# Memory tiles on the weights' queue, an early batch of exponentials, and attention outputs transposed by DMA

**Profile.** The page is one execution under the profiler, slowest core; times in us unless marked ns, Lnnn a source line. Parts: engine busy times, 40 slices in busy tenths (PEclk is TensorE's granted clock), DMA queues, the critical chain, the costliest instruction groups (busy, mean ns, idle before and its releaser), DMA issues.

```text
span 550.2 us, 11750 instructions; the slowest of 8 cores (547.0 to 550.2 us)
## 1 busy us (share of the span) xinstructions
PE 502.4 (91%) x3224; PEld 245.2 (45%) x3224; DVE 356.1 (65%) x990; ACT 337.1 (61%) x578; POOL 158.8 (29%) x257
## 2 busy tenths in 40 slices
PE   1788798898999999999999999999999999998874
PEld 1344363443454444544454445444454445443331
DVE  2341743567656876688557855687668857776685
ACT  4152615677567767776677756786678755685522
POOL 3630610223313421234223431342123412332131
PEclk9999979799999999999999999999999999998999
DMA  7999994341654444445542574344434342222234
GB/s 184 155 244 214 220 228 100 97 128 43 172 103 114 134 135 135 116 135 136 134 134 61 123 175 104 97 136 134 135 117 135 96 95 78 79 77 77 78 120 187
DMA packets 43121, 71.09 MB, mean 129 GB/s; under 512 B 27953, under 2 KB 28081, under 8 KB 42162
## 3 DMA queue, kind: packets, MB, share of 16 engines
q1 hardware_dynamic: 41042, 59.34, 38.2%
q0 software_dynamic: 2016, 11.01, 11.0%
HBM read 56.18 MB, written 16.78 MB: 133 GB/s over the span
## 4 chain that ended last, share of the span: by engine, by line
PE 71%; DVE 8%; issue 7%; ACT 5%; DMA 4%; POOL 3%; SPq 1%; DVEq 0%; POOLq 0%; ACTq 0%
PE bk L325 34%; PE bk L493 16%; PE bk L332 8%; PE bk L341 3%; PE bk L419 2%; DMA sb_gpost<-gpost 2%; DVE sb_vhat L812 2%; DVE sb_xs L770 1%; ACT sb_junk L596 1%; POOL sb_rs L1039 1%; DMA sb_xa<-x 1%; DVE sb_tO L886 1%; PE bk L462 1%; PE bk L408 1%; PE bk L471 1%
## 5 line engine op out<-in xcount | busy, mean ns | idle before, releaser
L325 PE MATMUL bk<-sb_hT,sb_win_bf 128*128 128x512 bf16 x1088 | 260.4, 385 | 4.0 <-DVE sb_hT L780 3.2
L325 PEld LDWEIGHTS bk<-sb_hT,sb_win_bf 128*128 128x128 bf16 x1088 | 101.0, 99 | 113.3 <-issue 14.1
L493 PE MATMUL bk<-sb_wout_bf,sb_yT 128*128 128x512 bf16 x512 | 121.8, 381 | 7.4 <-DVE sb_tO L886 5.5
L1047 POOL TENSOR_TENSOR sb_yT<-sb_tA,sb_gu 128x512 bf16<-128x512 f32 x32 | 50.2, 1570 | 91.8 <-DVE sb_tA L831 80.5
L493 PEld LDWEIGHTS bk<-sb_wout_bf,sb_yT 128*128 128x128 bf16 x512 | 47.2, 98 | 66.2 <-issue 15.8
L886 DVE TENSOR_TENSOR sb_tO<-bk,sb_gpost 128x512 f32<-128x512 f32 x64 | 43.9, 686 | 45.2 <-ACT sb_junk L675 43.0
L675 ACT ACTIVATE sb_junk<-bk 128x512 bf16<-128x512 f32 x64 | 38.2, 597 | 52.8 <-PE bk L493 49.6
L332 PE MATMUL bk<-sb_win_bf,sb_hT 128*128 128x512 bf16 x256 | 60.1, 380 | 0.0
L892 DVE SCALAR_TENSOR_TENSOR sb_xd<-sb_tO,sb_r,sb_xd 128x1024 f32<-128x1024 f32 x32 | 41.1, 1284 | 13.9 <-POOL sb_r L1059 10.7
L841 DVE TENSOR_TENSOR sb_E<-sb_E,sb_EBT 128x512 bf16<-128x512 f32 (+1 forms) x64 | 44.8, 741 | 0.1
L831 DVE SCALAR_TENSOR_TENSOR sb_tA<-bk,sb_vgcol,sb_biasA 128x128 f32<-128x128 f32 x128 | 36.0, 343 | 7.4 <-PE bk L431 7.4
(11 more groups left out here) (85 smaller groups left out, 586.5 us busy)
## 6 DMA issues: line engine op xcount, KB each, us to landing
sb_xd<-x SPq DMA_DIRECT2D x32, 512.0 KB, 4.1
out<-sb_xd SPq DMA_DIRECT2D x32, 512.0 KB, 2.9
sb_xa<-x SPq DMA_DIRECT2D x28, 512.0 KB, 5.0
sb_win_bf<-win POOLq DMA_DIRECT2D x4, 1024.0 KB, 27.0
sb_xa<-x POOLq DMA_DIRECT2D x4, 512.0 KB, 16.2
sb_xa<-mem SPq DMA_DIRECT2D x4, 512.0 KB, 18.5
sb_wout_bf<-wout POOLq DMA_DIRECT2D x2, 1024.0 KB, 17.3
sb_wmem_bf<-wmem POOLq DMA_DIRECT2D x1, 1024.0 KB, 23.2
```

What stands on the lines that cost most here:

```text
L325: r = q.matmul(out=o[:], lhsT=win_cols(k, col, P), rhs=hT[s % 2][:, k, :], start=(k == 0), stop=(k == 7))
L493: r = q.matmul(out=o[:], lhsT=yT[n % 3][:, k, :], rhs=wout_bf[half][:, k, :], start=(k == 0), stop=(k == 7))
L1047: q.tensor_tensor(out=yT[n % 3][:, 0:4, :], in0=tA[n % 2][:].rearrange("p (g c) -> p g c", g=4), in1=gu[s % 2][:, :, t * P:(t + 1) * P], o ...
```

**Old kernel.**

| What | Before |
|---|---|
| Time, median of 3 runs | 550.92 us |
| Profiled execution: time, span of its slowest core | 551.76 us, 550.2 us |
| TensorE busy over the span | 502.4 us (91%) |
| TensorE busy, 160 to 260, 260 to 360, 360 to 460 us | 99.43, 99.37, 99.24 us of 100 |
| TensorE busy, 60 to 80 and 100 to 120 us | 15.89 and 17.29 us of 20, granted clock 0.83 in both |
| DMA share, 20 to 80 us; 160 to 260 us | 0.98 to 1.03; 0.45 |
| VectorE, ScalarE busy, 160 to 260 us | 74.16, 72.74 us of 100 |

**Reference program.**

```python
h = rms_norm(x, pre_norm_g)
a_u, a_v, sq, sk, sv, mq, z = split(h @ w_in)          # 512 512 256 128 128 256 1024 columns
y_a = chunked_spatial_gating(gelu(a_u), gelu(a_v), v_norm_g, v_norm_b, w_spatial, b_spatial)  # chunks of 128
y_b = sliding_window_attention(sq, sk, sv, attn_sinks, rel_bias)   # window 128, 4 q heads, 2 kv heads of 64
mk, mv = split(rms_norm(mem, mem_norm_g) @ w_mem_kv)               # 256 memory tokens
y_c = memory_cross_attention(mq, mk, mv)                           # 4 heads of 64
y = concat(y_a, y_b, y_c) * silu(z)
x = x + rms_norm(y @ w_out, post_norm_g)
```

**Change tried.** In the prologue the memory tiles are loaded by GpSimd's queue, between `win` pieces 3 and 4, and no longer by SyncE's; their transposes on TensorE stand ahead of the four v groups of block 0. The exponentials of tiles 0 and 1 of the window and all of block 0's memory exponentials form one batch ahead of the steps. The masks are loaded as one copy and broadcast, and the spatial bias comes as a ready 128x512 tile in place of a one-row fp32 matmul. SyncE's small loads wait until six tiles are normalised.

In the steps, for tiles 0 to 28, `y_transposes` is gone from TensorE: SyncE issues a transposing DMA from `ybc` into `yT`, ahead of that step's `transpose_x`; `y_out` gates `yT` in place, and stands behind `out_scale(k, 1)`, where it stood ahead of `vhat_out`. The last three tiles keep TensorE's transposes.

```diff
+Y_DMA = LAST + 1
     def sync(q):
+        def transpose_y(n):
+            q.wait_ge(v_pvs, n + 1)
+            q.wait_ge(v_pvm, n + 1)
+            if n >= 3:
+                q.wait_ge(p_out, 2 * (n - 2))
+            q.dma_start(out=yT[n % 3][:, 4:8, :], in_=ybc[:], transpose=True).then_inc(d_y[n % 2], 16)
...
+        q.wait_ge(v_xs, 6)
         q.dma_start(out=gmem[:], in_=gmem_d).then_inc(d_gmem, 16)
-        for i in range(4):
-            load_xa(q, 8 + i, mem_d[i * P:(i + 1) * P, :])
...
+            if k < Y_DMA:
+                transpose_y(k + 1)
             if n is not None:
                 transpose_x(n)
     def tensor(q):
...
-            if n:
+            if n > Y_DMA + 1:
                 q.wait_ge(v_ctr, n)
+            elif n:
+                q.wait_ge(v_pvs, n)
...
-            q.matmul(out=bk[B_D][:], lhsT=ones_f, rhs=wsm, start=True, stop=True)
-            q.matmul(out=bk[B_S1][:], lhsT=ones_f[0:1, :], rhs=bsrow, start=True, stop=True).then_inc(p_bias, 1)
+            q.matmul(out=bk[B_D][:], lhsT=ones_f, rhs=wsm, start=True, stop=True).then_inc(p_bias, 1)
...
-        for j in G_V:
+        for i, j in enumerate(G_V):
+            transposes(8 + i)
             project(0, j)
         project(0, G_SV)
-        project(0, G_Z[4])
-        project(0, G_Z[5])
-        transposes(8)
-        transposes(9)
-        project(0, G_Z[6])
-        transposes(10)
-        project(0, G_Z[7])
-        transposes(11)
+        for c in range(4, 8):
+            project(0, G_Z[c])
+        spatial_bias()
         mem_kv(0)
         mem_kv(1)
-        project(0, G_Z[0])
-        project(0, G_Z[1])
+        for c in range(4):
+            project(0, G_Z[c])
         window_logits(0)
-        project(0, G_Z[2])
+        project(1, G_V[0])
         mem_logits(0, 0)
-        project(0, G_Z[3])
         mem_logits(0, 1)
-        spatial_bias()
-        project(1, G_V[0])
         for k in range(-1, LAST + 1):
...
-            y_transposes(n)
     def scalar(q):
...
-        window_exp(0, 0)
-        window_exp(0, 1)
+        for c in range(4):
+            project(0, G_Z[c])
+        for kv in range(2):
+            window_exp(0, kv)
         mem_exp(0, 0)
         mem_exp(0, 1)
-        project(0, G_Z[2])
-        project(0, G_Z[3])
+        for kv in range(2):
+            window_exp(1, kv)
+        mem_exp(0, 2)
+        mem_exp(0, 3)
         project(1, G_V[0])
     def vector(q):
         def y_out(n):
-            q.wait_ge(p_ctr, n + 1)
             q.wait_ge(a_pj, pos(s, G_Z[7]) + 1)
-            if n >= 3:
+            if n <= Y_DMA:
+                q.wait_ge(d_y[n % 2], y_count(n))
+                v = yT[n % 3][:, 4:8, :]
+            else:
+                q.wait_ge(p_ctr, n - Y_DMA)
                 q.wait_ge(p_out, 2 * (n - 2))
-            v = bk[B_S1][:, 0:256].bitcast(BF16).rearrange("p (k c) -> p k c", k=4)
+                v = bk[B_S1][:, 0:256].bitcast(BF16).rearrange("p (k c) -> p k c", k=4)
...
             gate_z_of(g[0:3])
-            y_out(n)
             for i in v_tiles(g[0:3]):
                 vhat_out(i)
             gate_z_of(last)
             if k >= 0:
                 out_scale(k, 1)
+            y_out(n)
+            if k >= 0:
                 finish(k)
     def gpsimd(q):
...
         load_win(3)
-        load_win(4)
...
-        load_win(5)
         for ja in range(4, 8):
             rms(ja)
+        for i in range(4):
+            load_xa(q, 8 + i, mem_d[i * P:(i + 1) * P, :])
+        load_win(4)
+        load_win(5)
         q.dma_start(out=wmem_bf[:].rearrange("p k c -> p (k c)"), in_=wmem_d).then_inc(d_wmem, 16)
         load_win(6)
+        for ja in range(8, 12):
+            rms(ja)
         for n in range(4):
             rstd(n)
-        for ja in range(8, 12):
-            rms(ja)
```

More of the change, by code:

```diff
@@ L105, in build_program @@
     wsT_d = din("wsT", [P, 512])
-    cmask_d = din("cmask", [P, 512])
-    bsrow_d = din("bsrow", [1, 512])
+    cmask_d = din("cmask", [P, P])
+    bsb_d = din("bsb", [P, 512])
     ebias_d = din("ebias", [P, 1024])
-    emask_d = din("emask", [P, 1024])
+    emask_d = din("emask", [P, 256])
     sinks_d = din("sinks", [P, 4])
@@ L138, in build_program @@
     junk = sb("junk", [P, D], BF16)
+    warm = sb("warm", [P, 4])
     ssA = ring("ssA", [P, 1], F32, 4)
@@ L171, in build_program @@
     wsT_f = xd[0][:, 0:512]
-    cmask_f = xd[0][:, 512:1024]
+    cmask_f = xd[0][:, 512:640]
+    emask_f = xd[0][:, 640:896]
     wsm = xd[1][:, 0:512]
@@ L175, in build_program @@
     ones_f = xd[1][:, 640:768]
-    bsrow = tO[0:1, 0:512]
+    bsb = tO[:, 0:512]
     memT = Em[0][:].rearrange("p h m c -> p (h m) c")
@@ L187, in build_program @@
     d_tr = [sem(f"d_tr{i}") for i in range(2)]
+    d_y = [sem(f"d_y{i}") for i in range(2)]
     d_gpreb = sem("d_gpreb")
@@ L194, in build_program @@
     d_ident, d_gpre, d_gmem, d_gpost, d_vgcol = sem("d_ident"), sem("d_gpre"), sem("d_gmem"), sem("d_gpost"), sem("d_vgcol")
-    d_sinks, d_ebias, d_emask = sem("d_sinks"), sem("d_ebias"), [sem("d_emask0"), sem("d_emask1")]
-    d_wsT, d_cmask, d_vbcol, d_bsrow = sem("d_wsT"), sem("d_cmask"), sem("d_vbcol"), sem("d_bsrow")
+    d_sinks, d_ebias, d_emask = sem("d_sinks"), sem("d_ebias"), sem("d_emask")
+    d_wsT, d_cmask, d_vbcol, d_bsb = sem("d_wsT"), sem("d_cmask"), sem("d_vbcol"), sem("d_bsb")
     p_tr, p_pj, p_mkv, p_lg = sem("p_tr"), sem("p_pj"), sem("p_mkv"), sem("p_lg")
@@ L206, in build_program @@
         sem("v_sp"), sem("v_E"), sem("v_den"), sem("v_rden"), sem("v_pvs"), sem("v_rdm"), sem("v_pvm"), sem("v_ctr"))
-    v_o, v_fin, v_ident, v_wsm, v_wsT, v_bias, v_bias1, v_ebt = (
-        sem("v_o"), sem("v_fin"), sem("v_ident"), sem("v_wsm"), sem("v_wsT"), sem("v_bias"), sem("v_bias1"), sem("v_ebt"))
+    v_o, v_fin, v_ident, v_wsm, v_wsT, v_bias, v_ebt = (
+        sem("v_o"), sem("v_fin"), sem("v_ident"), sem("v_wsm"), sem("v_wsT"), sem("v_bias"), sem("v_ebt"))
+    g_mh = sem("g_mh")
     g_ms, g_ra, g_rr, g_va, g_rs, g_ya, g_s2, g_r2, g_ones = (
@@ L220, in xa_tile @@
     def xa_tile(ja):
-        if 4 <= ja < 8:
-            return xa[ja % 4], d_xw[ja % 4], 16
-        return xa[ja % 4], d_xa[ja % 4], 16 * (ja // 4 + (1 if ja < 4 else 0))
+        if 4 <= ja < 12:
+            return xa[ja % 4], d_xw[ja % 4], 16 * (ja // 4)
+        return xa[ja % 4], d_xa[ja % 4], 16 * (ja // 4 - 1 if ja >= 12 else 1)
     def load_xa(q, ja, src):
@@ L240, in tr_count, with y_count @@
         return 16 * ((n - T_DMA) // 2 + 1)
+    def y_count(n):
+        return 16 * (n // 2 + 1)
     def out_bank(n, half):
@@ L264, in load_residual @@
                 q.wait_ge(v_bias, 1)
+                q.wait_ge(v_ebt, 2)
             q.dma_start(out=xd[n % 2][:], in_=x_d[n * P:(n + 1) * P, :]).then_inc(d_xd[n % 2], 16)
@@ L271, in sync @@
             load_x(q, n)
+        q.wait_ge(v_xs, 6)
         q.dma_start(out=gmem[:], in_=gmem_d).then_inc(d_gmem, 16)
-        for i in range(4):
-            load_xa(q, 8 + i, mem_d[i * P:(i + 1) * P, :])
         q.dma_start(out=wsT_f, in_=wsT_d).then_inc(d_wsT, 16)
         q.dma_start(out=cmask_f, in_=cmask_d).then_inc(d_cmask, 16)
-        q.dma_start(out=bsrow, in_=bsrow_d).then_inc(d_bsrow, 16)
-        q.dma_start(out=vbcol[:], in_=vbcol_d).then_inc(d_vbcol, 16)
+        q.dma_start(out=emask_f, in_=emask_d).then_inc(d_emask, 16)
         q.dma_start(out=EBT[:], in_=ebias_d).then_inc(d_ebias, 16)
         q.dma_start(out=esink[:], in_=sinks_d).then_inc(d_sinks, 16)
-        for h in range(2):
-            q.dma_start(out=tA[h][:], in_=emask_d[:, h * 512:(h + 1) * 512]).then_inc(d_emask[h], 16)
+        q.dma_start(out=bsb, in_=bsb_d).then_inc(d_bsb, 16)
+        q.dma_start(out=vbcol[:], in_=vbcol_d).then_inc(d_vbcol, 16)
         load_x(q, 8)
@@ L500, in spatial_bias @@
             q.wait_ge(g_ones, 1)
-            q.wait_ge(d_bsrow, 16)
-            q.wait_ge(v_hT, 12)
-            q.matmul(out=bk[B_D][:], lhsT=ones_f, rhs=wsm, start=True, stop=True)
-            q.matmul(out=bk[B_S1][:], lhsT=ones_f[0:1, :], rhs=bsrow, start=True, stop=True).then_inc(p_bias, 1)
+            q.matmul(out=bk[B_D][:], lhsT=ones_f, rhs=wsm, start=True, stop=True).then_inc(p_bias, 1)
         q.wait_ge(v_ident, 1)
@@ L545, in tensor @@
             w0, w1 = logits_tiles(k)
-            window_logits(w0)
+            if k >= 0:
+                window_logits(w0)
             project(*g[0])
+            if k < 0:
+                window_logits(w0)
             spatial(n)
@@ L676, in out_square @@
                          accum_out=ss2[n % 2][:, half:half + 1]).then_inc(a_sq2, 1)
+        q.wait_ge(g_mh, 1)
+        q.activation(out=warm[:], in_=mhalf[:], func=AF.Gelu_apprx_tanh)
         for ja in range(4):
@@ L681, in scalar @@
             project(0, j)
[L682 to L685, removed]
+        project(0, G_U[0])
+        square(4)
+        project(0, G_U[1])
+        square(5)
+        square(6)
+        square(7)
+        project(0, G_U[2])
```

(73 more changed lines are left out.)

**Effect.** Run time went up by 0.76%.

The changed kernel took 555.58 us in the median of six runs, from 555.25 to 557.95 us; the kernel before took 552.42 us beside it. The ratio is 1.0076, with a 95% interval of 1.0058 to 1.0094: a little slower, and clear of the noise. In some executions of any of these kernels the cores of one die run at a lower clock and the time is some 20 us or more longer; the medians and ranges given here include those, the ratios and the averages over runs do not.

What follows compares the result with a forecast made beforehand. The prediction took TensorE to bound the steps, over 99% busy between 160 and 460 us, and to idle in the prologue. It summed 550.9 - 6.4 + 2 - 6 = 540.5 us, range 531.5 to 549.5 us.

Steps and rivals of the forecast that it cites:

- The prologue term: Prologue: shorter waits for memory tiles (6.3 us sum) and exponentials (4.3 us), less low clock, no fp32 matmul; 6 us won.
- the low clock: Prologue: granted clock of 0.83 after TensorE idles; its removal, with the one-row fp32 matmul's, worth some 3 us.
- The steps' term: Steps: removing TensorE's transposes for 29 tiles at 0.22 us each wins 6.4 us; about 2 us taken back.
- the later `y_out`: Each block's busiest step: `y_out` behind `out_scale` starts the next output projection some 0.3 us later, six times; about 2 us.
- The weight pieces behind the memory tiles: Prologue: weight pieces 4 to 6 queue behind the memory tiles, moving part of the wait to the z groups; no separate size.
- The wait of 1.6 us for `out_scale`: Prologue: a wait of 1.6 us for `out_scale` was to stay, counted within the 6 us.
- The way to end slower: Steps: the DMA transpose ahead of x's in SyncE's queue delays six blocks by 4.14 us each; 25 us more, 565 us.

**Why the prediction was wrong.**

The forecast was 540.5 us, within 531.5 to 549.5 us. The kernel took 555.6 us, 0.76% more than before.

**The main cause.** The gated attention values of the first tile reach the output projection too late, because two other pieces of work were put in front of them. On VectorE, `y_out`, which gates the attention outputs, now stands behind two normalisations of v. On ScalarE, the gelu of the v group and the square of x tile 8, on which VectorE's queue waits next, now stand behind the whole batch of exponentials: the gelu ran at 104.0 us, although its matmuls had ended at about 92.8 us. TensorE waited 5.3 us for `y_out` on the slowest core (3.0 to 5.3 us on the eight) and then ran its next groups at half clock, and by tile 1 the changed kernel was 5.3 us behind (median of the cores). With the gelu and the square put back between two halves of the batch, and nothing else, the ratio to the kernel before fell from 1.0076 to 0.9991 (0.9965 to 1.0017). With `y_out` moved behind the normalisations in the kernel before, and nothing else, it rose to 1.0090 (1.0057 to 1.0122). With both undone the first output projection came 6.3 us earlier than in the changed kernel.

**The prologue term, 6 us won, is the step that failed.** The prediction took TensorE's waits for the memory tiles and for the exponentials, and said that earlier tiles and one batch would remove most of the second and half of the first sum (6.3 us, x tiles included). They did: of the first, the memory tiles' 4.1 us went, and the second fell from 4.3 to 1.6 us. TensorE came to the matmuls of the memory keys 2.2 us earlier (73.7 us, 75.9 us before, medians of the cores). But the prediction looked at who waits on TensorE, and not at what the new order puts behind the batch in ScalarE's queue. A wait of 3.0 us for the gelu behind the batch came in, and 5.3 us for `y_out` on top. Nor did the low clock go, which the prediction counted in: on the slowest cores the granted clock rose from 0.83 to 1.00 between 60 and 80 us, but fell from 1.00 to 0.83 between 120 and 140 us. With the new prologue alone the time was 1.0008 (0.9993 to 1.0024) of before, so nothing was won. With both delays undone, the first output projection came 2.5 us earlier than before the change; that is what remained of the 6 us, at that place.

**The steps' term, 6.4 us won and 2 us given back, was mis-sized, in two ways.** The 0.22 us for a tile's transposes is right: steps that TensorE bounds fell by that amount, from 17.09 to 16.87 us and from 13.88 to 13.65 us. It doesn't hold for 29 tiles, however. In the step with two v groups VectorE bounds the next output projection, and `y_out` behind `out_scale` made it 0.42 us longer (0.44 us with the move alone), not 0.3 us; this step and the one behind it take 28.57 us together, and took 28.56 us before. From tile 2 to tile 26 the gain was 1.5 us. And the prediction counted the later `y_out` only in the busiest steps. In the first step there is no `out_scale`, but two normalisations of v that wait for GpSimd, and there the move costs several times as much: with the move alone the first output projection started 2.0 us later.

**The weight pieces behind the memory tiles**, which the prediction feared, cost little: TensorE's waits for weights between 18 and 140 us come to 0 to 1.3 us on the eight cores. The wait of 1.6 us for `out_scale`, which was to stay, is not there in the changed kernel, whose tile came later itself; with both delays undone one of 1.1 us was there again on the slowest core.

**The way to end slower** that the prediction named, x transposes held up in SyncE's queue by 4.14 us in each block, is not what happened. They landed after 3.1 us (median; 3.2 us before), and the slowest core had no wait for one.

**Why undoing both delays wins nothing in time.** With `y_out` at its old place and the gelu and the square ahead of the second half of the batch, the time was 1.0017 (0.9985 to 1.0049) of before, although tile 0 was 2.5 us ahead. `y_out` then waited 34.6 us in all for its DMA's landing, 20 times on the slowest core, and TensorE 10.9 us for the `out_scale` behind it. So the place behind `out_scale` hides a landing that the old place doesn't, and pays for it in the first step and with two v groups. Where `y_out` stands late, the DMA transposes do win: with the old prologue and that place the time was 1.0090 of before with TensorE's transposes and 1.0031 with the DMA's. Whether a place between the two, or one for the first step alone, keeps both was not tried.

**What to carry to other kernels.**

When work is moved off the engine that bounds a kernel, follow the queues of the others too: for each engine, list what now stands in front of the operation that feeds the next output, above all in the first step, where nothing is buffered yet. Before operations are batched to save table loads, look at what is awaited behind the batch, and whether the batch's own inputs are there when it starts; here a gelu and a square behind it cost more than the batch won. A saving per tile counts only in the steps that this engine bounds, so take it from the lengths of the steps, kind by kind.

**What the runs showed of the hardware.**

A transposing DMA of 128x512 bf16 within SBUF landed 4.3 us after its issue in the median when it was issued less than 1.5 us behind a load of 512 KB in the same queue (96 of 200 in the changed kernel), and 2.4 us after it otherwise. One of twice the size took 3.1 us in the median. What it replaces held TensorE for 0.22 us. Read early in VectorE's queue, it held that engine for 28.0 and 34.6 us in all; read behind `out_scale`, not at all.

Idle time of TensorE cost more than its length: after 5.3 us of waiting, the next 8 matmuls took 3.57 us at half the clock (granted clock 0.50, 1.2 GHz), not 1.89 us.

Cores that run the same program end apart, and a landing on VectorE's path drew them further apart. The slowest core took 5.4 us more than the fastest in the average of the runs of the changed kernel, and 5.4 us more in the kernel before (28 runs); with `y_out` put back to where it waits for the landing it was 9.8 us, and 10.5 us with both delays undone. The slowest core sets the time, so a gain of the median core can be lost on it.
